# Reordering ScalarE's and VectorE's work in and around three attention stages

**Profile.** How to read it: one execution, slowest core, us unless ns; L and a number is a source line. 1 busy time by engine, 2 the same in 40 slices (tenths; PEclk the granted TensorE clock), 3 DMA queues, 4 the chain that set the end, 5 groups by cost and what they waited for, 6 DMA issues and landing times.

```text
span 1033.7 us, 13517 instructions
## 1 busy us (share of the span) xinstructions
PE 1027.4 (99%) x5010; PEld 850.3 (82%) x5010; DVE 631.7 (61%) x649; ACT 473.0 (46%) x550; POOL 71.9 (7%) x85
## 2 busy tenths in 40 slices
PE   9999999999999999999999999999999999999998
PEld 6888888888877888888888888888888888888887
DVE  6555455755677654454665488876877676445453
ACT  6534345555465534344543542345437354434432
POOL 2000000120100000000010003262000000000000
PEclk9999999999999999999999999999999999999999
DMA  9655556563324555565746653335435646555541
GB/s 314 230 191 194 191 178 219 188 203 122 104 83 163 169 198 184 182 202 182 245 131 196 201 165 99 109 121 163 150 107 191 202 165 204 188 194 186 200 165 41
DMA packets 116664, 178.78 MB, mean 173 GB/s; under 512 B 5640, under 2 KB 73488, under 8 KB 116496
## 3 DMA queue, kind: packets, MB, share of 16 engines
q1 hardware_dynamic: 115808, 174.82, 51.8%
q10 hardware_dynamic: 304, 1.70, 0.6%
q0 software_dynamic: 512, 1.71, 0.6%
HBM read 177.15 MB, written 2.63 MB: 174 GB/s over the span
## 4 chain that ended last, share of the span: by engine, by line
PE 97%; DVE 2%; issue 0%; DMA 0%; ACT 0%; SPq 0%; POOL 0%; ACTq 0%; DVEq 0%
PE gu L519 14%; PE gu L523 14%; PE gu L522 14%; PE acc L519 11%; PE acc L523 11%; PE acc L522 11%; PE tp L519 3%; PE tp L523 3%; PE tp L522 3%; PE acc L889 2%; PE tp L659 1%; PE gu L766 1%; PE acc L748 1%; PE tp L562 1%; PE acc L778 1%; PE gu L769 0%
## 5 line engine op out<-in xcount | busy, mean ns | idle before, releaser
L1570 DVE TENSOR_TENSOR wlo<-raw,whi 128x2048 fp32r<-128x2048 f32 x149 | 346.4, 2328 | 183.2 <-ACT whi L1072 182.4
L1072 ACT ACTIVATE whi<-raw 128x2048 fp32r<-128x2048 f32 x150 | 286.4, 1912 | 142.2 <-PE acc L523 93.2
L519 PE MATMUL gu<-whi,act_hi 128*128 128x512 f32 x592 | 235.1, 397 | 0.0
L522 PE MATMUL gu<-wlo,act_hi 128*128 128x512 f32 x592 | 230.9, 390 | 0.0
L523 PE MATMUL gu<-whi,act_lo 128*128 128x512 f32 x592 | 230.7, 390 | 0.0
L523 PEld LDWEIGHTS gu<-whi,act_lo 128*128 128x128 f32 x592 | 111.2, 188 | 24.0
L519 PEld LDWEIGHTS gu<-whi,act_hi 128*128 128x128 f32 x592 | 111.2, 188 | 23.1 <-DVE act_lo L1596 0.5
L522 PEld LDWEIGHTS gu<-wlo,act_hi 128*128 128x128 f32 x592 | 111.3, 188 | 21.6
L519 PE MATMUL acc<-whi,hT_hi 128*128 128x512 f32 x240 | 93.7, 390 | 0.0
L523 PE MATMUL acc<-whi,hT_lo 128*128 128x512 f32 x240 | 93.4, 389 | 0.0
L522 PE MATMUL acc<-wlo,hT_hi 128*128 128x512 f32 x240 | 93.4, 389 | 0.0
(11 more groups left out here) (276 smaller groups left out, 1348.2 us busy)
## 6 DMA issues: line engine op xcount, KB each, us to landing
raw<-in_w_in SPq DMA_DIRECT2D x96, 512.0 KB, 4.5
raw<-in_down SPq DMA_DIRECT2D x66, 512.0 KB, 3.9
raw<-in_gate SPq DMA_DIRECT2D x64, 512.0 KB, 4.0
raw<-in_up SPq DMA_DIRECT2D x64, 512.0 KB, 4.9
raw<-in_w_out SPq DMA_DIRECT2D x16, 512.0 KB, 4.7
raw<-in_w_branch_hg SPq DMA_DIRECT2D x8, 512.0 KB, 4.3
raw<-in_w_branch_attn SPq DMA_DIRECT2D x8, 512.0 KB, 4.7
post<-in_post_gains SPq DMA_DIRECT2D x3, 512.0 KB, 5.8
```

The source lines that it names most:

```text
L519: pe.matmul(out, hi, w_hi, start=start, stop=False)
L522: pe.matmul(out, hi, w_lo, start=False, stop=False)
L1072: act.activation(split_weights(k)[0], raw[:, k % RING, :], ACT.Copy).then_inc(hi_ready, 1)
L1570: dve.tensor_tensor(w_lo, raw[:, k % RING, :], w_hi.bitcast(F32), ALU.subtract).then_inc(lo_ready, 1)
```

**Starting point.**

| what | value |
|---|---|
| time, median of 3 runs | 1035.19 us (1035.17 to 1035.5) |
| the profiled execution's own time | 1035.5 us |
| its span | 1033.7 us |
| PE (TensorE matmul) busy | 1027.4 us, 99% |
| DVE (VectorE) busy | 631.7 us, 61% |
| ACT (ScalarE) busy | 473.0 us, 46% |
| PE's share of the chain that ended last | 97% |
| mean granted clock | 1.000 |

**Computes.**

```
# first block: x -> ffn -> mixer -> ffn
fq, fk, fv, fgate, dq, dk, dv = jnp.split(h @ w_in, IN_SPLITS, axis=-1)
fox_o = causal_block_attention(fq, fk, fv, cumsum(log_sigmoid(fgate)))     # 8 heads
a1, a2 = causal_block_attention(q1, k1, v), causal_block_attention(q2, k2, v)   # 4 heads
diff_o = rms_norm(a1 - lam * a2, subln_g) * (1.0 - lam_init)
m = jnp.concatenate([fox_o, diff_o], axis=-1) @ w_out
...
# second block: two branches, merged by gates, then an ffn
o = hgrn2_mix(q, f_logit, i, g, lb, out_gain)            # 8 heads, chunkwise recurrence
o2 = moba_attention(rms_norm(q), rms_norm(k), v, rel_table)   # 8 heads, causal here
```

**Modification.** The squares of the second block's queries move from steps 42 and 43 to steps 46 and 47. In the first block's attention, ScalarE copies block 15 out and splits the next piece before the exponentials of pair 1, and takes two of the square sums one step earlier in its program; VectorE copies block 15 out before the maxima of pair 1. In pair 4, VectorE splits a piece (`next_lo` 21) ahead of the copy of block 23, the copy goes behind the weights of pair 4, and one rest (`fill_rest`) behind that pair's output.

```diff
-MOBA_Q_SQUARES = [42, 43]
+MOBA_Q_SQUARES = [46, 47]
...
                 next_hi(N_WIN, 0, 13)
                 weights_out(0)
                 q_out(1)
+                block_out(N_WIN, 0, 15)
+                next_hi(N_WIN, 0, 15)
                 exps(1)
-                block_out(N_WIN, 0, 15)
+                squares(0)
                 weights_out(1)
-                next_hi(N_WIN, 0, 15)
                 q_out(2)
-                squares(0)
                 next_hi(N_WIN, 0, 17)
                 exps(2)
+                squares(1)
                 weights_out(2)
-                squares(1)
                 q_out(3)
...
                 weights_out(0)
                 k_out(1)
                 output(0)
+                block_out(N_WIN, 0, 15)
                 maxima(1)
-                block_out(N_WIN, 0, 15)
                 next_lo(N_WIN, 0, 13)
...
                 fill_scaled(T_WOUT, 0)
                 fill_scaled(T_WOUT, 1)
-                block_out(N_WIN, 0, 23)
+                next_lo(N_WIN, 0, 21)
                 fill_rest(T_WOUT, 0)
                 late_maxima(5)
                 weights_out(4)
+                block_out(N_WIN, 0, 23)
                 k_out(6)
                 maxima(5, late_found=True)
+                output(4)
                 fill_rest(T_WOUT, 1)
-                output(4)
-                next_lo(N_WIN, 0, 21)
```

**Effect.** The kernel now needs 0.61% more time.

| what | before | after |
|---|---|---|
| time, median of 5 runs | 1035.19 us (1035.01 to 1035.81) | 1040.57 us (1040.48 to 1042.54) |
| the profiled execution's own time | 1035.5 us | 1043.96 us |
| its span | 1033.7 us | 1042.2 us |
| mean granted clock in it | 1.000 | 0.996 |

The ratio is 1.0061, with a 95% interval of 1.0047 to 1.0076: the change costs 5.4 us. The profiled execution is one of those in which the granted clock fell for a few microseconds; executions of the changed kernel at a mean clock of 0.999 or 1.0 took 1040.35 to 1040.57 us, those at 0.996 to 0.998 took 1041.93 to 1044.44 us.

What follows compares the result with a forecast made beforehand. The prediction took TensorE to bound the kernel everywhere (1027.4 us busy in a span of 1033.7). Its terms, 1.9 + 2.3 − 0.3 = +3.9 us, gave 1039.1 us, between 1036.5 and 1040.5.

Steps and rivals of the forecast that it cites:

- the squares of the second block: Second block: sums leave two crowded steps, where TensorE lost 0.2 to 0.4 us behind VectorE, for idle time: −0.3 us.
- Pair 1's exponentials: Differential attention, second pair: ScalarE's copy and split delay the exponentials from 252.39 to near 254.45; TensorE loses about 1.9 us.
- Pair 4's copy: Turn to forgetting attention: low half first, block out near 294.1; TensorE waits about 2.7 us, 0.4 returns, net +2.3 us.

**Why the prediction was wrong: one of three terms had the wrong sign.**

The change made the kernel 5.4 us slower, 1040.57 against 1035.19 us, because each of its three parts puts work ahead of something that TensorE then waits for. Taken over alone, pair 1's part cost 1.7 us, the squares' 1.8 us, and pair 4's 1.5 us at full clock: 5.0 us together, against 5.2 to 5.4 us for executions of the whole change at full clock (1040.35 to 1040.57 less 1035.19). Eight of 15 executions of the whole change took longer, 1041.93 to 1044.44 us, all at a mean granted clock of 0.996 to 0.998. The prediction said slower, +3.9 us, 1039.1 us, with a range that ended at 1040.5, just under the measured time.

**The step that failed: the squares of the second block.** The prediction saw two crowded steps relieved and idle time on VectorE and ScalarE where the sums would go, and booked −0.3 us. The relief came: the wait of 0.23 us at step 44 was gone and TensorE gained 0.3 us there. With the squares alone moved, though, that gain was gone again 17 us later (TensorE was 0.37 us ahead of its old times before the step, 0.67 at it, 0.38 at 690.80 us). And the sums feed a third engine, which the prediction never looked at. GpSimd forms the reciprocal roots in the order of its program: queries, keys, the keys' scaling, two transfers, then the recurrence's norm, which TensorE awaits. Before, the queries' two roots were done by 682.5 us, ahead of 5.96 us in which GpSimd idled for the keys' sums; with the second square in step 47, one of them ran only after such an idle time and pushed everything behind it. With its scaling it took 2.02 us of the chain. TensorE then waited 1.65 us ahead of the second block's attention. The squares alone in steps 46 and 47 took 1037.14 us; in steps 45 and 46 they took 1035.27 us, no change, although VectorE and ScalarE do the same work nearly as late. So it is that one root's place in GpSimd's queue, not the lateness of the work in general. (A later root took 0.9 us longer and the keys' scaling 0.6 us less than before; that is a small part of it.) Idle time of an engine was no proof of slack: the chain from the sums through GpSimd to TensorE had some 0.3 us of it (in the kernel before VectorE's last product in the chain ended at 705.32, and TensorE began at 705.65).

**Pair 1's exponentials: right, and about the right size.** The copy and the split ahead of the exponentials were to cost TensorE 1.9 us; the part alone cost 1.7 us (1037.05 us). What the prediction left out is that VectorE's copy ahead of the maxima delays the exponentials too. With the split put back and only the copies ahead, the kernel still lost 0.95 us (1036.30 us). The two overlap, so the sum did not suffer, but taking the split away brought back less than half of the loss.

**Pair 4's copy: right wait, its net cost too large.** TensorE was to wait about 2.7 us for the late copy of block 23, net 2.3 us. It waited 2.09 us, and was 2.3 us late at that product; at full clock (four of nine executions) the part cost 1.5 us in all, so some 0.8 us, not 0.4, came back. The first 0.35 of it came at the transposes right behind the product (from 4.12 to 3.77 us behind the old times in the whole change); where the rest came back no trace shows, since both profiled executions ran the next stretch at a lower clock. The 2.28 us of split is enough for most of the loss: with the copy put back first and only the split left ahead, the kernel still lost 1.3 us (1036.72 us), and TensorE waited 1.39 us for the next thing in VectorE's program. The late copy without the split was not run; by the rows of the two timelines it would have the block out near 293.1 us, some 1.7 us after the product's old start (an estimate), so either of the two could hold TensorE up.

**What was not in the prediction: the clock.** Behind the wait for block 23 the profiled execution of the changed kernel ran TensorE at a granted clock of 0.50, that is 1.2 of 2.4 GHz, from about 296.9 to 303.7 us, with busy time of 2.00 in every 2 us. TensorE's lag grew from 3.77 to 6.72 us in that stretch. Pair 4's part alone shows it too, in the profiled execution (0.50 from about 294.2 to 301.1 us, its wait of 2.09 us ending at 293.4), and its executions spread from 1036.80 to 1042.21 us. With pair 4's copy put back first, where TensorE is held up 1.39 us at once instead of 2.09, the clock was 1.0 in all ten executions, 1036.42 to 1037.29 us. The wait is not the only occasion for it: the kernel before showed 0.998 in 2 of 18 executions beside pair 4's part (1037.07 and 1037.20 us) and the squares alone in 1 of 10 (1039.31 us), against 4 of 9 with pair 4's part and 8 of 15 with the whole change. That the clock gate of an idle array passes half of the clock, and that this gate knows these two levels only, is what the Trainium skill says ("TensorE: Matmul & The Clock Gate", section "What's actually happening"); the 0.50 above agrees with the two levels. Why it falls in some executions and not in others, with the same wait, is open: executions without a profile show only their mean clock. Nor can the excess of each be put down to the clock alone, since one execution of pair 4's part took 1038.70 us, and one of the squares alone 1038.63 us, at 1.0.

The direction, slower, to which it gave 0.82, was right. That the sum missed by only 1.5 us is in part luck: pair 1's and pair 4's terms were too large by 0.2 and 0.8 us, which hid part of the error in the squares. The range was too narrow for what it rested on: a term of a third of a microsecond, read from one wait and two engines, was off by 2.1 us (−0.3 forecast, +1.8 measured).

**What to carry to other kernels.**

Before moving work into an engine's idle time, follow its result to the engine that TensorE really waits for, through every queue that works in program order: a small instruction that arrives after its idle gap instead of in it delays all that is queued behind it. Where the profile names one instruction as the releaser of a wait, look at the longest one ahead of it in that engine's program; here, putting the named copy first handed most of the wait to the next instruction (1.39 of 2.09 us). And where TensorE is nearly always busy, price a new wait of some 2 us with a chance of a stretch at the lower clock behind it.

**What the runs showed of the hardware that I had not expected.**

One wait of 2.09 us in a kernel whose TensorE is 99% busy was followed by some 6.8 us at a granted clock of 0.50 in the profiled executions of two kernels, while other executions of the same kernels had a mean clock of 1.0. Waits of 0.98 to 1.65 us, in the profiled executions of four other kernels, were not followed by any fall (1.000 over the span). GpSimd took 1.64 to 1.66 us for a reciprocal root of 128x8 elements, and once in each of the two kernels with squares in steps 46 and 47 2.51 and 2.52 us; what lengthens that one was not tried.
